# A second FFN with seven half-block products per tile and its down projection in four lots

## The edit

The second FFN becomes a third user of the half-block routine `ffn_s`, with one plain tile pair and 21 by seven products. Its lots are 7, 5, 5 and 5 tiles; steps that end a lot other than the last go to `x` with no norm work, those of the last lot feed the third FFN's norm and token sums. The mixer's output steps feed the second FFN's token sums. The sample states use a ring of three and are updated at down steps 0, 2, 4, 6 of the first three lots and at two blocks of the second and third. `ffn_plain` is gone.

```diff
-STG = (0, 2)
-NPS = (3, 1)
+NPS = (3, 1, 1)
+LOTS = ((0, 11, 22), (0, 7, 12, 17, 22), (0, 11, 22))
...
+        E_IN_DOWN, E_IN_UP = (0, 2, 4, 6), (1, 3)
+        E_DOWN = {(0, d): m for m, d in enumerate(E_IN_DOWN)}
+        E_UP = {}
+        for c in (1, 2):
+            for i in E_IN_UP:
+                E_UP[FIRST[1][c] + i] = len(E_DOWN) + len(E_UP)
+            for d in E_IN_DOWN:
+                E_DOWN[(c, d)] = len(E_DOWN) + len(E_UP)
+        ER = 3
...
# TensorE
             def ffn_s(q):
 
-                for c in range(2):
+                for c in range(NLOT[q]):
+                    last = c + 1 == NLOT[q]
...
                     for d in range(KD):
-                        if d >= 4 - 2 * c:
-                            pe.wait_ge(S("x_r"), X_R[q] + KD * c + d - 3 + 2 * c)
-                        three(DN[q] + KD * c + d, d, FB, 0, fh_hi, fh_lo, pair(dn_pair(c, d)), True, True,
-                              "h_lo" if d == 0 else None, F0[q] + c * FB)
+                        held = 2 if last else 4
+                        if d >= held:
+                            pe.wait_ge(S("x_r"), X_R[q] + KD * c + d + 1 - held)
+                        three(DN[q] + KD * c + d, d, lot_tiles(q, c), 0, F_HI[q], F_LO[q], pair(dn_pair(q, c, d)), True, True,
+                              "h_lo" if d == 0 else None, F0[q] + LOTS[q][c])
...
# VectorE, the down steps of ffn_s
                     for d in range(KD):
                         u = DN[q] + KD * c + d
                         if d + 2 < KD:
-                            lo(u + 2, d, FB)
-                        elif c and d + 1 == KD:
+                            lo(u + 2, d, kt)
+                        elif last and d + 1 == KD:
                             lo(u + 1, 0, KD)
-                        if not c and d == 2:
-                            lot_low(FIRST[q][1], A_LOT)
-                        if not c and d == KD - 1:
-                            lot_low(FIRST[q][1], B_LOT)
-                            weight_sums(FIRST[q][1])
+                        if not last and d == 2:
+                            lot_low(FIRST[q][c + 1], A_LOT)
+                        if not last and d == KD - 1:
+                            lot_low(FIRST[q][c + 1], B_LOT)
+                            weight_sums(FIRST[q][c + 1])
...
+                        down_out(q, c, d)
+                        if q == 1 and (c, d) in E_DOWN:
+                            new_state(E_DOWN[(c, d)])
+                        if last and q == 1:
+                            if d + 1 == KD:
+                                lo(u + 2, 1, KD)
+                            n_low_s(2, d)
+                            acc_add(xs, d, d % 2)
+                            if d in (2, 4, 6):
+                                token_low(2, d // 2 - 1)
+                            if d in (1, 3, 5):
+                                token_sums(2, d // 2)
...
# VectorE, the mixer's output steps
-                n_low(X_STAGE["out_e"], d)
+                if d + 1 == KD:
+                    lo(first_unit["up1"] + 1, 1, KD)
+                n_low_s(1, d)
                 acc_add(X_STAGE["out_e"], d, d % 2)
-            ffn_plain()
-            third_tiles()
-            ffn_s(1)
+                if d in (2, 4, 6):
+                    token_low(1, d // 2 - 1)
+                if d in (1, 3, 5):
+                    token_sums(1, d // 2)
+            for q in (1, 2):
+                third_tiles(q)
+                ffn_s(q)
```

More of the change, by code:

```diff
@@ L201, in hybrid_trunk @@
         z = place("z", [P, KD, T], at=n_at)
+        tile_at = h_at + 28 * T * 4
+        sm_hi = place("sm_hi", [P, NT, 7, HT], F32R, at=n_at)
+        sm_lo = place("sm_lo", [P, NT, 7, HT], F32R, at=tile_at)
+        raw_m_at = tile_at + 7 * NT * HT * 4
+        raw_m = place("raw_m", [P, 4 * NT * P], at=raw_m_at)
+        ring_at = raw_m_at + 4 * NT * P * 4
+        e_upd = place("e_upd", [P, 6, DH], at=ring_at)
+        mid_lots = 7
+        fm_at = tile_at - 2 * mid_lots * T * 4
+        fm_hi = place("fm_hi", [P, mid_lots, T], F32R, at=fm_at)
+        fm_lo = place("fm_lo", [P, mid_lots, T], F32R, at=fm_at + mid_lots * T * 4)
+        sum_at = n_at + 7 * NT * HT * 4
+        sm_sum = place("sm_sum", [P, 4 * NT * P], at=sum_at)
+        m_lot = []
+        for i in range(2):
+            at = sum_at + 4 * NT * P * 4 + i * 2 * 3 * NT * P * 4
+            m_lot.append((place(f"m_hi{i}", [P, 3 * NT * P], F32R, at=at), place(f"m_lo{i}", [P, 3 * NT * P], F32R, at=at + 3 * NT * P * 4)))
+        assert sum_at + 4 * NT * P * 4 + 4 * 3 * NT * P * 4 <= fm_at
+        for i in range(2):
+            bs[1].append(place(f"bs1{i}", [P, 4, HT], at=h_at + 4 * T * 4 + i * 2 * T * 4))
+            ts[1].append(place(f"ts1{i}", [P, 4, HT], at=h_at + 12 * T * 4 + i * 2 * T * 4))
+        bm_hi = place("bm_hi", [P, NT, HT], F32R, at=h_at + 16 * T * 4)
+        bm_lo = place("bm_lo", [P, NT, HT], F32R, at=h_at + 18 * T * 4)
+        S_HI, S_LO = (s_hi, sm_hi, s_hi), (s_lo, sm_lo, s_lo)
+        B12_HI, B12_LO = (b12_hi, bm_hi, b12_hi), (b12_lo, bm_lo, b12_lo)
+        F_HI, F_LO = (fh_hi, fm_hi, fh_hi), (fh_lo, fm_lo, fh_lo)
+        SUM, A_OF = (s_sum, sm_sum, s_sum), (a_lot, m_lot, a_lot)
+        RAW = [(w_raw[:, :, :].rearrange("p a b -> p (a b)")[:, 0:4 * NT * P], r[:, :]) for r in (raw_b, raw_m, raw_b)]
         cur[0] = h_at
@@ L435, in multiplied @@
             return reach("c_qk", 3 * (n // 4) + n % 4) if n % 4 else reach("c_fa", n // 4 + 1)
[L437 to L444, removed]
+        E_IN_DOWN, E_IN_UP = (0, 2, 4, 6), (1, 3)
[7 more added lines that the diff above has]
+        ER = 3
+        assert sorted([*E_DOWN.values(), *E_UP.values()]) == list(range(2 * NS))
+        e_uses = [len(range(i, 2 * NS, ER)) for i in range(ER)]
+        slot_base = lambda i: (64 + 16 * e_uses[i] if i < ER else 64) if i < 4 else 16 * e_uses[i - 4] if i - 4 < ER else 0
+        kept_base = lambda i: 16 * e_uses[i] if i < ER else 0
         X_STAGE = {"dn0": 1, "out_e": 2, "dn1": 3, "dn2": 4, "out_o": 5, "dn3": 6}
@@ L580, in ffn_s @@
                         load(i, i % 2, src, KD, True)
-                for c in range(2):
-                    for b in range(FIRST[q][c] + c, LAST[q][c] + 1):
+                for c in range(NLOT[q]):
+                    for b in range(FIRST[q][c] + min(c, 1), LAST[q][c] + 1):
                         raw_load(b, wg, wu)
+                        if q == 1 and b == FIRST[1][0] + 1:
+                            for m in range(ER):
+                                even_load(m)
+                        if b in E_UP and E_UP[b] >= ER:
+                            even_load(E_UP[b])
                     sp.wait_ge(S("f_sum2"), LAST[q][c])
@@ L661, in weight_sums @@
             def weight_sums(b):
-                n = NT * P
-                a21, a22, a11 = (raw_of[raw_set(b)][:, i * n:(i + 1) * n] for i in range(3))
-                s2, s1 = (s_sum[:, i * n:(i + 1) * n] for i in range(2))
+                n, q = NT * P, BLOCKS[b][0]
+                a21, a22, a11 = (raw_of(b)[raw_set(b)][:, i * n:(i + 1) * n] for i in range(3))
+                s2, s1 = (SUM[q][:, i * n:(i + 1) * n] for i in range(2))
                 if b:
@@ L977, in first_tiles, with third_tiles @@
                 h_high(1)
-            def third_tiles():
-                token_high(1, 3)
-                norm_root(NORM_S[1], by_rstd)
-                a_high(FIRST[1][0])
-                b_high(FIRST[1][0])
+            def third_tiles(q):
+                token_high(q, 3)
+                norm_root(NORM_S[q], by_rstd)
+                a_high(FIRST[q][0])
+                b_high(FIRST[q][0])
             def ffn_s(q):
-                for c in range(2):
+                for c in range(NLOT[q]):
                     for b in range(FIRST[q][c], LAST[q][c] + 1):
@@ L1645, in weight_sums @@
                 n = NT * P
-                a21, a22, a11, a12 = (raw_of[raw_set(b)][:, i * n:(i + 1) * n] for i in range(4))
-                s2, s1, s3, s4 = (s_sum[:, i * n:(i + 1) * n] for i in range(4))
+                a21, a22, a11, a12 = (raw_of(b)[raw_set(b)][:, i * n:(i + 1) * n] for i in range(4))
+                s2, s1, s3, s4 = (SUM[BLOCKS[b][0]][:, i * n:(i + 1) * n] for i in range(4))
                 dve.wait_ge(*raw_loaded(b))
@@ L1731, in first_tiles, with third_tiles, down_out @@
                 h_low(1)
-            def third_tiles():
-                b, u = FIRST[1][0], first_unit["up2"]
-                token_sums(1, 3)
-                token_low(1, 3)
-                rows_factor(NORM_S[1])
+            def third_tiles(q):
+                b, u = FIRST[q][0], first_unit[f"up{q}"]
+                token_sums(q, 3)
+                token_low(q, 3)
+                rows_factor(NORM_S[q])
                 lot_low(b, A_LOT)
                 lot_low(b, B_LOT)
-                plain(F0[1], u)
+                plain(F0[q], u)
                 weight_sums(b)
```

(46 more changed lines are left out.)

343 lines of the change are left out of this document (148 added, 195 removed).

## What the kernel has to compute

```
def swiglu(x, wg, wu, wd):
    return (jax.nn.silu(x @ wg) * (x @ wu)) @ wd
...
    for layer in range(DEPTH):
        ng = prm['norm_g'][layer]
        x = x + 0.5 * swiglu(rmsnorm(x, ng[0]), prm['ffn_w_gate'][layer, 0], prm['ffn_w_up'][layer, 0], prm['ffn_w_down'][layer, 0])
        hn = rmsnorm(x, ng[1])
        ...
        x = x + y
        x = x + 0.5 * swiglu(rmsnorm(x, ng[2]), prm['ffn_w_gate'][layer, 1], prm['ffn_w_up'][layer, 1], prm['ffn_w_down'][layer, 1])
```

## Where the time went without the edit

| | |
|---|---|
| median time | 2415.31 us |
| span of the profiled execution | 2411.3 us |
| TensorE busy | 2352.7 us, 98% |
| VectorE busy | 1584.0 us, 66% |
| ScalarE busy | 918.5 us, 38% |
| GpSimd busy | 458.9 us, 19% |
| TensorE's granted clock | 9 tenths or more in all 40 slices |

### Its profile

How to read it: one execution, slowest core, us unless ns; L and a number is a source line. 1 busy time by engine, 2 the same in 40 slices (tenths; PEclk the granted TensorE clock), 3 DMA queues, 4 the chain that set the end, 5 groups by cost and what they waited for, 6 DMA issues and landing times.

```text
span 2411.3 us, 43421 instructions
## 1 busy us (share of the span) xinstructions
PE 2352.7 (98%) x18401; PEld 2231.4 (93%) x18401; DVE 1584.0 (66%) x2156; ACT 918.5 (38%) x1298; POOL 458.9 (19%) x566
## 2 busy tenths in 40 slices
PE   8999999999999999999999999999999999999998
PEld 7999999999799999999999999989555699999998
DVE  7956955577765444458956957832788876666654
ACT  5533534443433222235524533234444433222222
POOL 0201200133001101001201230001212113444442
PEclk9999999999999999999999999999999999999999
DMA  4333334332125534333333352322444556888974
GB/s 132 105 108 91 100 89 136 89 87 75 49 58 157 150 111 143 110 97 105 104 99 88 112 100 75 95 71 59 158 157 158 170 163 225 291 293 297 296 238 168
DMA packets 445917, 326.20 MB, mean 135 GB/s; under 512 B 15993, under 2 KB 393125, under 8 KB 445581
## 3 DMA queue, kind: packets, MB, share of 16 engines
q1 hardware_dynamic: 425624, 273.33, 38.6%
q0 software_dynamic: 13232, 42.10, 4.9%
q10 hardware_dynamic: 6896, 8.44, 1.0%
HBM read 278.95 MB, written 44.99 MB: 134 GB/s over the span
## 4 chain that ended last, share of the span: by engine, by line
PE 84%; DVE 10%; DMA 3%; issue 2%; ACT 2%; SPq 0%; DVEq 0%; ACTq 0%
PE ps L2597 56%; PE ps L2690 16%; PE ps L3209 3%; DMA m_c_ring<-in_state_mlstm_C 2%; PE ps L2999 2%; DVE m_qcs L2360 1%; PE ps L2833 1%; PE ps L3135 1%; DVE m_acc L2360 1%; DVE m_rstd L1580 1%; PE ps L3122 0%; PE ps L3121 0%; PE ps L2892 0%; PE ps L2957 0%; DVE m_tmp L2372 0%
## 5 line engine op out<-in xcount | busy, mean ns | idle before, releaser
L2597 PE MATMUL ps<-m_n_hi,m_w_hi 128*128 128x260 f32 x2432 | 494.4, 284 | 6.0 <-DVE m_w_lo L1565 5.3
L2597 PE MATMUL ps<-m_n_hi,m_w_lo 128*128 128x260 f32 x2432 | 491.2, 284 | 0.0
L2597 PE MATMUL ps<-m_n_lo,m_w_hi 128*128 128x260 f32 x2432 | 490.2, 283 | 0.0
L1565 DVE TENSOR_TENSOR m_w_lo<-m_w_raw,m_w_hi 128x1024 fp32r<-128x1024 f32 (+1 forms) x226 | 304.9, 1349 | 253.8 <-ACT m_w_hi L836 157.6
L2597 PEld LDWEIGHTS ps<-m_n_hi,m_w_hi 128*128 128x128 f32 x2432 | 376.5, 189 | 9.3 <-issue 5.9
L2597 PEld LDWEIGHTS ps<-m_n_hi,m_w_lo 128*128 128x128 f32 x2432 | 376.0, 189 | 0.0
L2597 PEld LDWEIGHTS ps<-m_n_lo,m_w_hi 128*128 128x128 f32 x2432 | 375.2, 189 | 0.0
L836 ACT ACTIVATE m_w_hi<-m_w_raw 128x1024 fp32r<-128x1024 f32 (+1 forms) x194 | 213.9, 1102 | 187.5 <-PE ps L2597 181.4
L2597 PE MATMUL ps<-m_fh_hi,m_w_lo 128*128 128x260 f32 x1056 | 212.7, 283 | 0.0
L2597 PE MATMUL ps<-m_fh_hi,m_w_hi 128*128 128x260 f32 x1056 | 212.6, 283 | 0.0
L2597 PE MATMUL ps<-m_fh_lo,m_w_hi 128*128 128x260 f32 x1056 | 212.3, 282 | 0.0
(11 more groups left out here) (518 smaller groups left out, 4616.7 us busy)
## 6 DMA issues: line engine op xcount, KB each, us to landing
m_w_raw<-in_ffn_w_down SPq DMA_DIRECT2D x64, 704.0 KB, 4.6
m_c_ring<-in_state_mlstm_C SPq DMA_DIRECT2D x128, 256.0 KB, 3.7
m_u_ring<-in_state_mlstm_C SPq DMA_DIRECT2D x128, 256.0 KB, 5.7
out_C_s<-m_u_ring POOLq DMA_DIRECT2D x128, 256.0 KB, 5.5
m_w_raw<-in_ffn_w_gate SPq DMA_DIRECT2D x47, 512.0 KB, 4.7
m_w_raw<-in_ffn_w_up SPq DMA_DIRECT2D x47, 512.0 KB, 4.7
m_w_raw<-in_ev_w_in SPq DMA_DIRECT2D x32, 512.0 KB, 4.0
m_w_raw<-in_ml_w_in SPq DMA_DIRECT2D x32, 512.0 KB, 4.1
```

The lines of the kernel that those rows point to most:

```text
L1565: v.tensor_tensor(w_lo[:, j % 2, 0:kt * P], w_raw[:, j % 2, 0:kt * P], w_hi[:, j % 2, 0:kt * P].bitcast(F32), ALU.subtract).then_inc(S("w_ ...
L2597: last = mm(out[:, t, :], w[:, j % 2, c], r[:, k0 + k, t * HT:(t + 1) * HT], start=start and k == 0 and n == 0, stop=stop and k == kt - 1 ...
```

## Measured

New time over old: 1.0036, so close to no change.

The kernel became slower: 2425.88 us (median of six runs, 2422.42 to 2426.34) against 2416.15 us beside it, a ratio of 1.0036 with a 95% interval of 1.0026 to 1.0046. The forecast was 2415 us, about no change; slower had the largest of the three chances, by a little, and 2425.88 lies just inside the range.

What follows compares the result with a forecast made beforehand. The prediction took TensorE to bound the kernel and summed -23 + 17 + 2.5 + 1.5 + 1.5 us to about nothing. It forecast 2415 us, range 2403 to 2427.

Steps and rivals of the forecast that it cites:

- slower: Whole kernel: slower by over 0.2%, chance 0.35, against 0.33 for faster by over 0.2% and 0.32 for within 0.2%.
- The yardstick: Second FFN: as good as the third, which takes 359.1 us against 381.4, it would save about 23 us.
- 17 in the last lot: Second FFN's last lot: TensorE waits for VectorE, so the third FFN starts about 17 us later.
- small losses: Outside the last lot: token sums in mixer output steps, lot changes and sample states, summed as 2.5 + 1.5 + 1.5 us.
- the mixer's output steps and the start behind them: Mixer's output steps: the token sums go into them too, a loss of 2 to 3 us.
- the lot changes: Second FFN: two more lot changes, a loss of 1 to 2 us.
- the sample states: Second FFN: sample states in blocks and steps that leave VectorE little room, a loss of 1 to 2 us.
- VectorE's step of 6.2 us: Second FFN's last lot: VectorE needs about 6.2 us a step, ScalarE waits and weight remainder included, against TensorE's 3.6.
- the last step reached 45 us into the lot: Second FFN's last lot: the last step is reached some 45 us in instead of 29, delaying the third FFN.
- strongest way to a gain: Second FFN's last lot: ScalarE and VectorE overlap better in short steps, it loses only 8 us, giving 2405 us.

## Review

### Why the prediction missed

**Main cause.** The change cost 10 us because its down projection ends in a short lot in which VectorE, not TensorE, sets the pace. A step of that lot is 30 matmuls, 3.6 us of TensorE, and 5.9 us of VectorE on average, waits for ScalarE included, since VectorE must scale the result, add it to x and form the next norm's halves, squares and token sums. From the start of that lot to the third FFN's first down lot the kernel took 168.4 us where 147.2 would have been smooth: 21.2 of the 32.6 us lost. With nothing but the order of work changed in this lot (VectorE's norm work and ScalarE's part of it one step later), the stretch fell to 162.0 us and the ratio to the kernel before from 1.0036 to 1.0014; with a last lot of seven tiles its loss fell to 11.3 us. The 32.6 us lost outweigh the 23.7 that the seven products give.

**The yardstick was right.** The prediction took the third FFN as the measure of the gain, 23 us. By the rows after, it is 23.7: 10.24 us a block, and down lots without loss where VectorE has no norm work (40.41 us for 336 matmuls).

**The step that failed: the terms for the losses, all set too small.** The gain of 23 us was to be met by 17 in the last lot and 5.5 of small losses, which gave "about nothing". The small losses measured 11.3: the mixer's output steps and the start behind them, 2 to 3 in the prediction, cost 4.6; the lot changes, 1 to 2, cost 2.2; the sample states, 1 to 2, about 4.5. The last lot cost 21.2. The states are the term most out of size: the five-tile lots leave VectorE little room exactly where they were put, and without them the stretch between the first and the last down lot fell from 217.9 to 213.4 us, and the kernel by 5 us. The chance given to "slower" was the largest, but the forecast time was not on its side.

**The last lot: mechanism right, size small.** The prediction had VectorE's step of 6.2 us set the pace, the last step reached 45 us into the lot, and a loss of 17. The step was right, 5.9 us on average. But the first step's result came only 6.6 us into the lot, as TensorE first waited 0.9 us for the last hidden tile's remainder and VectorE then made the weight remainder of a later step ahead of the result. So the last step was reached after 48.0 us. The rest is the start of the third FFN, where the clock fell: TensorE stood still for 6.0 us before the first tile, and that tile's 48 matmuls then took 8.55 us where 48 took 5.8 before, with a matmul every 0.217 us at first and every 0.120 later. The granted clock, 0.68 of full speed on average from 1112 to 1121 us, was at the lower of its two levels, 1.2 GHz, and rose to 2.4 within the tile; over the lot before it had averaged 0.92. A stretch of the changed kernel with its granted clock (the last figures: clock, DMA), and ScalarE's row that takes the root behind that tile:

```profile
1112.00:1121.00 9.00, 8.95 (x51) 8.89 (x52) 6.50 (x10) 4.24 (x5) 0.47 (x1) 0.68 0.43 120
...
1121.52 0.70 ACT L891 ACTIVATE m_rstd<-ps,m_vec 128x520 f32<-128x520 f32 x1 [1.74 <-PE ps L2625]
```

The prediction had no term for that. Of these 2.8 us at most 1.7 counted, as ScalarE stood idle only 1.74 us before the root. The Trainium skill's "TensorE: Matmul & The Clock Gate" (Part 1) has the clock fall when the array idles and rise again with activity; the trace agrees with the direction.

**What the states cost, and why.** By VectorE's busy time, mostly its own sums. Between the first and the last down lot VectorE was busy 184.4 us with the states and 168.5 without; 13.1 of the 15.9 us are its sums for the states, 2.9 the same other work taking longer. Moving GpSimd's share, the products, to ScalarE was tried three times: alone it took that stretch from 217.9 to 217.4 us, with lots of 5, 5, 5 and 7 tiles and the norm work delayed from 271.3 to 270.8, and in the last arrangement, with states loaded earlier and GpSimd's weight sums ahead of them, from 275.1 to 268.6. There the kernel's medians are 4.0 us apart, and the 275.1 is from the longest of twelve executions. In that last pair VectorE's scaling of a half tile, with two inputs in SBUF, is the group that changed most, and its sum with one input in PSUM did not change (between the bars: us in all, mean ns of one). Products on ScalarE:

```profile
L1713 DVE TENSOR_TENSOR m_tmp<-m_tmp,m_rstd 128x260 f32<-128x260 f32 x17 | 10.8, 637 | 0.6
...
L1706 DVE TENSOR_TENSOR m_tmp<-ps,m_acc 128x260 f32<-128x260 f32 x17 | 7.1, 419 | 5.5 <-PE ps L2714 5.5
```

and on GpSimd:

```profile
L1710 DVE TENSOR_TENSOR m_tmp<-m_tmp,m_rstd 128x260 f32<-128x260 f32 x17 | 13.5, 795 | 0.6
...
L1703 DVE TENSOR_TENSOR m_tmp<-ps,m_acc 128x260 f32<-128x260 f32 x17 | 7.1, 420 | 5.5 <-PE ps L2711 5.5
```

Single operations of the changed kernel show which of GpSimd's work does what. VectorE's remainder of 1024 columns, at 863.50 with GpSimd idle and at 867.51 beside GpSimd's weight sum (L712) and then its products, and the remainder of 1536 columns, at 860.07 with GpSimd idle and at 870.45 beside the products alone:

```profile
860.07 1.76 DVE L1680 TENSOR_TENSOR m_m_lo<-m_raw_m,m_m_hi 128x1536 fp32r<-128x1536 f32 x1 [0.28 <-ACT m_m_hi L952]
...
863.50 1.22 DVE L1680 TENSOR_TENSOR m_w_lo<-m_sm_sum,m_w_hi 128x1024 fp32r<-128x1024 f32 x1
...
867.38 1.38 POOL L712 TENSOR_TENSOR m_sm_sum<-m_sm_sum,m_w_raw 128x512 f32<-128x512 f32 x1
...
867.51 2.33 DVE L1680 TENSOR_TENSOR m_w_lo<-m_sm_sum,m_w_hi 128x1024 fp32r<-128x1024 f32 x1
...
870.45 1.84 DVE L1680 TENSOR_TENSOR m_m_lo<-m_w_raw,m_m_hi 128x1536 fp32r<-128x1536 f32 x1
```

So the large stretch, 1.22 to 2.33 us, is for more than half of its time beside the weight sum, which every half-block FFN has, and beside the products alone VectorE lost little here, 1.76 to 1.84. GpSimd loses more. Its four products of one state, among VectorE's work and in a pause of it:

```profile
868.75 4.65 POOL L746 TENSOR_SCALAR m_e_upd<-m_e_upd,m_ks 128x128 f32<-128x128 f32 x4
...
909.22 1.42 POOL L746 TENSOR_SCALAR m_e_upd<-m_e_upd,m_ks 128x128 f32<-128x128 f32 x4 [1.91 <-DMA m_e_upd<-e_scr]
```

The Trainium skill's "SBUF — State Buffer" (Who interferes with whom) says that a VectorE instruction with two SBUF inputs contends with a GpSimd instruction that reads SBUF, and that one with at most one SBUF input, outside the modes that use two ports, does not. The trace agrees on both: the rows above, while VectorE's sums from PSUM and one tile stay at 0.41 to 0.43 us throughout.

**The other side.** The prediction's strongest way to a gain, better overlap in the short steps with a loss of only 8 us in the last lot, did not happen by itself: the order of VectorE's work had ScalarE's answer awaited in every step (0.99 us in an even one). It took edits. With lots of 5, 5, 5 and 7, the norm work one step later in the last lot, state products on ScalarE with earlier loads, and GpSimd's weight sums ahead of the states, the kernel took 2412.28 us, 0.9979 [0.9970, 0.9989] of the kernel before. The part of each of the last edits was not tried by itself, other than that of the products' engine.

**What stays open.** Of the 4.6 us at the mixer's output steps, the runs settle only that delaying VectorE's norm work there gains nothing: 1.0043 [1.0028, 1.0059] alone, and in the last arrangement the stretch from these steps to the first down lot took 108.2 us without the delay, where an earlier arrangement with it took 112.0. The trace shows two parts. TensorE idled 2.28, 0.57 and 0.58 us between steps, where it idled once for 1.45 before. And the granted clock was 0.83 between 680 and 700 us where it was 1.00 before: the first 48 matmuls took 7.38 us and the next 96 took 13.28, where later ones at the full clock took 5.99 and 11.71, 3 us in all. Which of them causes which was not tried. Open, too, is why moving the products to ScalarE paid in one arrangement of three.

### What to carry to other kernels

Before a long accumulation is cut into short lots, set the other engines' work per step, waits between them included, against the shorter step, above all in the lot whose results feed the next stage: there the lot is late, and the next stage starts behind a pause. Put the longest lot last. Where a step is shorter than the work that follows it, let the engine that sets the pace do the previous step's follow-up while another engine answers for this one; where the step is about as long as that work, as in the mixer's output steps, the delay gave nothing here. Work moved off another engine pays only in an order that suits the new one: here the move by itself showed nothing and was worth 4 us in another arrangement. Small losses that are each given a guess deserve a row each; here three of them were out by factors of 1.5 to 3, all to the same side.

### What the runs showed that was not expected

- The cut itself is nearly free: three lots without norm work lost some 2 us in all in the second FFN and 3 in the third, while the third FFN's last lot, with norm work and the next mixer's gate sums, lost 13.6 us even without token sums or states.
- GpSimd's four small products took 1.42 us in a pause of VectorE and 4.65 us beside it. One VectorE operation took 2.33 in place of 1.22 us beside GpSimd's weight sum and then these products, but another beside the products alone 1.84 in place of 1.76.
- Moving the products to ScalarE was worth 4 us of the kernel in the last arrangement, and nothing clear in two earlier ones.
- After TensorE stood for 6.0 us, 48 matmuls took 8.55 in place of 5.8 us.
